# Splitting the last two expert gathers by side, and the final norm's weight applied ahead of its scale

## The diff under test

Two places at the end of the kernel are rewritten.

First, gathers 62 and 63 are each issued as two indirect DMAs of 128 rows of 4 KB. For them `w_experts` is seen as 32768 rows of 1024 floats, and the index is twice the expert's number plus the side. These indices are written by two small DVE instructions in the second half of `route(3)` into a new tile `last_sides`. POOL issues the input rows of 62, the input rows of 63, the output rows of 62, the output rows of 63. DVE goes on waiting for `gathered`, which for these two now stands for the input rows alone; PE waits besides for `second_side` before the matmuls of 62 and of 63.

Second, the final product is taken in two steps. When ACT has squared bank 6, DVE multiplies bank 6 by `fgain` into the free half of `hg` (`y_gained`). When the scale is there, DVE scales the first 288 columns (`F_SPLIT`) and ACT the other 224, each from SBUF to SBUF. Both stores wait for both.

```diff
+F_SPLIT = 288
+SIDES_FROM = PAIRS * TOPK - 2
...
             sp.wait_ge(f_dve, 1)
+            sp.wait_ge(f_act, 1)
             sp.dma_start(out[:, 0:512], hg[0:NQ, 0:512]).then_inc(stored, 16)
...
+            def gather_side(n, side, landed):
+
+                at = n - SIDES_FROM
+                nc.gpsimd.indirect_dma_start(out=rows[:, n % GRING, side, :], out_offset=None, in_=w_experts.rearrange("e (s d) -> (e s) d", s=2),
+                                             in_offset=bass.IndirectOffsetOnAxis(ap=last_sides[:, side, at:at + 1], axis=0)).then_inc(landed, 16)
...
                 if n >= GRING:
                     pool.wait_ge(added, n - GRING + 1)
...
+                else:
+                    gather_side(n, 0, gathered[n % GRING])
+            for n in range(SIDES_FROM, PAIRS * TOPK):
+                gather_side(n, 1, second_side[n - SIDES_FROM])
...
             nc.scalar.activation(rstd[:, KT + 1:KT + 2], sums[:, KT + 3:KT + 4], ACT.Exp, scale=-0.5).then_inc(f_r, 1)
+            act.wait_ge(f_r, 1)
+            act.wait_ge(y_gained, 1)
+            nc.scalar.mul(hg[:, F_SPLIT:512], hg[:, 512 + F_SPLIT:D], rstd[:, KT + 1:KT + 2]).then_inc(f_act, 1)
+            act.wait_ge(f_act, 1)
             act.wait_ge(f_dve, 1)
...
+                if i == PAIRS - 1 and half == 1:
+                    for side in range(2):
+                        nc.vector.tensor_scalar(last_sides[:, side, :], sel[:, half, TOP8 - 2:TOP8], 2.0, float(side), ALU.mult, ALU.add)
...
+            dve.wait_ge(y_squared, 1)
+            dve.wait_ge(dotted, PAIRS * TOPK)
+            nc.vector.tensor_tensor(hg[:, 512:D], ps[:, 6, :], fgain[:, :], ALU.mult).then_inc(y_gained, 1)
+            dve.wait_ge(y_gained, 1)
             dve.wait_ge(f_r, 1)
-            nc.vector.scalar_tensor_tensor(hg[:, 0:512], ps[:, 6, :], rstd[:, KT + 1:KT + 2], fgain[:, :], ALU.mult, ALU.mult).then_inc(f_dve, 1)
+            nc.vector.tensor_scalar(hg[:, 0:F_SPLIT], hg[:, 512:512 + F_SPLIT], rstd[:, KT + 1:KT + 2], None, ALU.mult).then_inc(f_dve, 1)
...
             for n in range(PAIRS * TOPK):
                 last = n == PAIRS * TOPK - 1
+                if n >= SIDES_FROM:
+                    pe.wait_ge(second_side[n - SIDES_FROM], 16)
                 pe.wait_ge(diag_ready, n + 1)
```

More of the change, by code:

```diff
@@ L209, in mixer_peer_kernel @@
         eidx = sb("eidx", [P, PAIRS, TOPK], U32)
+        last_sides = sb("last_sides", [P, 2, PAIRS * TOPK - SIDES_FROM], U32)
         dist = sb("dist", [P, PAIRS, TOPK])
@@ L271, in mixer_peer_kernel @@
             sem(n) for n in ("dist_ready", "exp_ready", "routed", "dotted", "gated", "diag_ready", "added"))
-        h_squared, h_summed, y_squared, y_summed, f_r, f_dve = (
-            sem(n) for n in ("h_squared", "h_summed", "y_squared", "y_summed", "f_r", "f_dve"))
+        h_squared, h_summed, y_squared, y_summed, y_gained, f_r, f_dve, f_act = (
+            sem(n) for n in ("h_squared", "h_summed", "y_squared", "y_summed", "y_gained", "f_r", "f_dve", "f_act"))
+        second_side = [sem(f"second_side{n}") for n in range(PAIRS * TOPK - SIDES_FROM)]
         block = ctx.enter_context(nc.Block())
@@ L450, in _ @@
                     pool.wait_ge(added, n - GRING + 1)
-                nc.gpsimd.indirect_dma_start(out=rows[:, n % GRING, :, :].rearrange("p a d -> p (a d)"), out_offset=None, in_=w_experts,
-                                             in_offset=bass.IndirectOffsetOnAxis(ap=eidx[:, i, k:k + 1], axis=0)
-                                             ).then_inc(gathered[n % GRING], 16)
+                if n < SIDES_FROM:
+                    nc.gpsimd.indirect_dma_start(out=rows[:, n % GRING, :, :].rearrange("p a d -> p (a d)"), out_offset=None, in_=w_experts,
+                                                 in_offset=bass.IndirectOffsetOnAxis(ap=eidx[:, i, k:k + 1], axis=0)
+                                                 ).then_inc(gathered[n % GRING], 16)
+                else:
+                    gather_side(n, 0, gathered[n % GRING])
+            for n in range(SIDES_FROM, PAIRS * TOPK):
+                gather_side(n, 1, second_side[n - SIDES_FROM])
         @block.scalar
```

## The computation

```python
def peer_ffn(x, w_query, sub_keys, w_down, w_up):
    ...
        eidx = jnp.take_along_axis(cidx, sel, axis=-1)
        gate = jax.nn.softmax(top, axis=-1)
        u = jnp.take(w_down, eidx, axis=0)
        act = jax.nn.gelu(jnp.einsum('thkd,td->thk', u, xb).astype(F32), approximate=False)
        vv = jnp.take(w_up, eidx, axis=0)
        return jnp.einsum('thk,thkd->td', (gate * act).astype(xb.dtype), vv)
    ...
def reference(...):
    ...
        h = h + peer_ffn(rmsnorm(h, norm2_w[l]), peer_w_query[l], peer_sub_keys[l], peer_w_down[l], peer_w_up[l])
    return rmsnorm(h, final_norm_w)[:, N_META:]
```

## Where the time went without the edit

| what | value |
|---|---|
| median of 3 runs | 358.79 us (358.08 to 359.29) |
| the profiled execution's own time | 357.52 us |
| its span, first to last instruction of the slowest core | 355.6 us (core 0) |
| spans of the 8 cores | 349.7 to 355.6 us |
| busy share of the span on core 0 | PE 74%, DVE 51%, ACT 29%, POOL 23% |
| q0 (the gathers) | 9216 packets, 67.11 MB, 55.2% of the 16 DMA engines' span |

### Its profile

How to read it: one execution, slowest core, us unless ns; L and a number is a source line. 1 busy time by engine, 2 the same in 40 slices (tenths; PEclk the granted TensorE clock), 3 DMA queues, 4 the chain that set the end, 5 groups by cost and what they waited for, 6 DMA issues and landing times.

```text
span 355.6 us, 3801 instructions; the slowest of 8 cores (349.7 to 355.6 us)
## 1 busy us (share of the span) xinstructions
PE 261.4 (74%) x1412; PEld 133.4 (38%) x1412; DVE 181.7 (51%) x412; ACT 103.3 (29%) x257; POOL 80.2 (23%) x76
## 2 busy tenths in 40 slices
PE   4978799999999999697666653566536566666863
PEld 1436689895899966353100001000101000001210
DVE  1748888244612022899434379543399444343442
ACT  4648350201132213215222224221224221122223
POOL 1002202020000000621843331723323632332000
PEclk9989999999999999879855555855555855555898
DMA  7999845014999995599999999999999999999981
GB/s 194 321 328 344 284 150 211 3 59 131 306 329 325 379 317 199 173 292 330 343 341 348 343 347 341 347 348 287 335 347 340 348 340 343 347 347 340 314 319 30
DMA packets 19469, 101.96 MB, mean 287 GB/s; under 512 B 2261, under 2 KB 2517, under 8 KB 11258
## 3 DMA queue, kind: packets, MB, share of 16 engines
q0 software_dynamic: 9216, 67.11, 55.2%
q1 hardware_dynamic: 10154, 34.47, 29.4%
q10 hardware_dynamic: 80, 0.13, 0.1%
HBM read 101.45 MB, written 0.26 MB: 286 GB/s over the span
## 4 chain that ended last, share of the span: by engine, by line
DMA 41%; PE 35%; DVE 9%; ACT 5%; issue 3%; POOL 3%; SPq 2%; POOLq 0%
DMA rows<-in_w_experts,eidx 37%; PE ps L969 15%; DMA raw<-in_w_blocks 4%; PE ps L1303 3%; POOL rows L451 3%; PE ps L1251 3%; PE ps L990 3%; DVE rows L932 2%; PE ps L1204 2%; PE ps L1163 2%; PE ps L1237 1%; ACT xn_h L490 1%; PE ps L1063 1%; PE ps L1264 1%; SPq L360 1%
## 5 line engine op out<-in xcount | busy, mean ns | idle before, releaser
L1303 PE MATMUL ps<-rows,diag 128*64 128x512 f32 x256 | 106.2, 935 | 71.8 <-ACT diag L649 71.6
L932 DVE SCALAR_TENSOR_TENSOR rows<-rows,hg 128x1024 f32<-128x1024 f32 x64 | 77.6, 1225 | 86.4 <-DMA rows<-in_w_experts,eidx 86.4
L451 POOL DMA_INDIRECT rows<-in_w_experts,eidx x64 | 69.5, 1087 | 181.4 <-PE ps L1303 104.0
L1303 PEld LDWEIGHTS ps<-rows,diag 128*64 128x64 f32 x256 | 17.9, 185 | 159.4 <-ACT diag L649 156.6
L644 ACT ACTIVATE acts<-dots,rstd 128x1 f32<-128x1 f32 x64 | 18.8, 294 | 123.8 <-DVE rows L932 123.8
L425 POOL TENSOR_TENSOR wk_l<-raw,wk_h 128x1024 fp32r<-128x1024 f32 x4 | 9.5, 2381 | 62.1 <-ACT wk_h L497 62.1
L649 ACT ACTIVATE diag<-gmask,acts 128x64 f32<-128x64 f32 x64 | 22.3, 348 | 2.1
L969 PE MATMUL ps<-xt_h,wk_h 128*128 128x272 f32 x64 | 18.8, 294 | 1.6 <-POOL wk_l L425 1.6
L990 PE MATMUL ps<-raw,xq 128*64 128x512 f32 x64 | 17.6, 685 | 2.7 <-DMA raw<-in_w_blocks 2.7
L969 PE MATMUL ps<-xt_h,wk_l 128*128 128x272 f32 x64 | 18.5, 290 | 0.0
L969 PE MATMUL ps<-xt_l,wk_h 128*128 128x272 f32 x64 | 18.4, 287 | 0.0
(11 more groups left out here) (230 smaller groups left out, 404.2 us busy)
## 6 DMA issues: line engine op xcount, KB each, us to landing
raw<-in_w_blocks SPq DMA_DIRECT2D x32, 512.0 KB, 13.5
wv<-in_w_blocks SPq DMA_DIRECT2D x16, 512.0 KB, 10.1
pq<-in_w_blocks SPq DMA_DIRECT2D x8, 512.0 KB, 11.2
xf<-in_x_keys SPq DMA_DIRECT2D x4, 512.0 KB, 8.6
rows<-in_w_experts,eidx POOLq DMA_INDIRECT x64, 23.0
rope<-in_rope SPq DMA_DIRECT2D x1, 544.0 KB, 12.7
ret<-in_ret SPq DMA_DIRECT2D x1, 544.0 KB, 7.5
wg<-in_w_gates SPq DMA_DIRECT2D x1, 256.0 KB, 12.5
```

Source lines behind the costliest of these rows:

```text
L451: nc.gpsimd.indirect_dma_start(out=rows[:, n % GRING, :, :].rearrange("p a d -> p (a d)"), out_offset=None, in_=w_experts, in_offset=bass. ...
L932: nc.vector.scalar_tensor_tensor(rows[:, n % GRING, 0, :], rows[:, n % GRING, 0, :], 1.0, hg[:, :], ALU.mult, ALU.mult, accum_out=dots[:, ...
L1303: ins = nc.tensor.matmul(column_tile(6, half), diag[:, n % DRING, :], rows[:, n % GRING, 1, half * 512:(half + 1) * 512], start=False, sto ...
```

## Timing with the edit

Run time stayed within half a per cent, down by 0.49%.

The changed kernel takes 356.85 us (median of 7 runs) beside 358.79 us for the kernel before; the ratio is 0.9951, with a 95% interval from 0.9936 to 0.9966. That is 1.76 us less (1.2 to 2.3), where 1.6 us were forecast. The slowest core's span went from 355.6 to 354.7 us between the two profiled executions, and their times from 357.52 to 356.70, where 354.0 and 355.9 were forecast; two single executions scatter by more than that.

What follows compares the result with a forecast made beforehand. The prediction took transfers to bound the gather stage, with a serial tail behind the last landing. Gathers 1.3 us plus final product 0.3 us made 1.6 us, from 358.79 to 357.2 us; range 356.2 to 358.7 us.

Steps and rivals of the forecast that it cites:

- What bounds the kernel: Gather stage: bound by transfers; behind the last landing a serial tail of 5.66 us to the stores, then 3.5 us of store.
- Landings of the halves: Gathers 62 and 63: half a gather takes 1.24 us, so four halves land at 342.7, 344.0, 345.2 and 346.46.
- the sign that the prediction set itself: Last gathers: prediction wrong if halves land 1.8 us apart or both at once, or PE finds last rows after unread pair.
- The last landing unmoved: End of gathers: last landing stays near 346.46; smaller packets could cost 0.2 us, which PE's queue hides.
- PE's unread pair as the next limit: PE between gathers 62 and 63: 63's matmuls start at 347.3, 0.8 us after their rows land, 1.2 us earlier than before.
- The table load: ACT behind 63's diagonal: load moves forward to 345.95 to 347.25, so the square can start at 348.42, making 1.3 us.
- The final product: Behind the root: weight product covered, stores start about 0.51 us behind the root instead of 0.78; 0.3 us gained.
- The sum: Whole kernel: 1.3 + 0.3 = 1.6 us less, from 358.79 to 357.2 us, 0.45%.
- Only the final product pays: Rival on the last gathers: four transfers drain together, only 0.3 us gained, 358.5 us; chance 0.20.
- A packet costs the same at half its size: Rival on the last gathers: each half takes 2.49 us, kernel 2.5 us slower, 361.3 us; chance 0.07.
- The larger gain: Rival on the tail: transfers set the end, PE free when last rows land; 2.0 to 2.1 us, 356.7 us; chance 0.10.

Runs made afterwards that it cites:

- e1: The changed kernel with the final product and store waits of the kernel before, so only the gathers split; ratio 0.9978 to the kernel before.
- e2: The kernel before with the final product in two steps and nothing else; ratio 0.9993 to the kernel before.
- e7: The changed kernel with the last 8 gathers each issued as two halves, input rows then output rows; ratio 0.9968 to the kernel before.
- e11: The kernel before with gathers 62 and 63 each issued as two DMAs of 64 partitions with 8 KB rows; 361.88 us in one execution.
- e3: The changed kernel without the unread pair of matmuls between gathers 62 and 63; 355.78 us in one execution, beside a median of 357.94 before.
- e9: The changed kernel with the unread pair between 62 and 63 moved ahead of 62's matmuls; median 355.41 us beside 357.33, ratio 0.9956.
- e4: The changed kernel with one semaphore for DVE's and ACT's shares, so SP waits once before its store; ratio 0.9886 to the kernel before.
- e8: The changed kernel with DVE scaling all 512 columns and ACT none; ratio 0.9962 to the kernel before.
- e5: The changed kernel measured again, with no edit; ratio 0.9965 to the kernel before.
- e10: The changed kernel with the four halves in the order input 62, output 62, input 63, output 63; 357.15 us in one execution.

## Afterwards

### Why the prediction was right, point by point

**What bounds the kernel.** Right: the tail behind the last landing is where the time went, and e1 and e2 show the two halves of the change as independent: each has the same stretches alone as with the other.

**Landings of the halves.** Half right. The output rows of 62 and of 63 land 1.20 to 1.31 us apart on all 8 cores, as forecast. The last two dots were to be 1.2 to 1.3 us apart too; core 5 has 1.30, because DVE was behind there and not because the rows landed so, and the others have 1.7 to 2.4. By the sign that the prediction set itself, half gathers 1.8 us apart, it would be wrong for the input rows. The step took the 2.49 us of core 0's last gathers in the earlier trace rows for the pace of all halves; already before, 61 and 62 are 2.96 us apart on the mean of the cores and 62 and 63 2.62, and the halves with the input rows cost more than their bytes besides. This does not hurt the cover, since the input rows of 63 still land about 2.5 us ahead of its output rows, longer than the 1.97 us they have to cover. It hurts the landing.

**The last landing unmoved.** Wrong: the step allowed 0 to 0.2 us and said that PE's queue hides it. It is 0.6 us later, and PE's queue does not hide it, because it hangs on the landing of 62's output rows, which is later too. The trace shows 0.3 us for each of the two more DMAs in a full queue, and e7 0.14 us: not the nothing that I read out of the spacing of whole gathers. The Trainium skill, page "DMA: Bandwidth & Descriptors", section "Anatomy of one DMA", puts about 2.0 us of fixed time on each DMA, an estimated 4 us for the two more; the trace shows far less than this figure for one DMA alone. Whether it is the number of DMAs or of packets stays open, since e11 did not separate them.

**PE's unread pair as the next limit.** Right as a mechanism, shown by e3 and e9. The size was off in the other direction: 0.54 us behind the landing instead of 0.8. The pair takes 0.86 us of PE's time and not the 1.03 of its row, and the pair of 61 is over when 62's output rows land, or ends with it (core 5), so 62's matmuls start 0.0 to 0.1 us behind them and not 0.2.

**The table load.** Right: square 1.08 us behind the last matmuls' start on all cores, 0.18 us gained of the 0.15 expected.

**The final product.** Weight product 0.69 us (0.684), over 0.15 us before the root; DVE's share 0.37 us (0.35), ACT's 0.48 us (0.47), ACT's store 0.57 us behind the root (0.51). What failed is the step that let both stores start together and land as before. SP's starts 0.42 us later, for its second wait, and just by that the stores no longer collide: 0.46 us gained instead of 0.27. e4 and e8 put both back together and lose 0.2 us.

**The sum.** 1.5 us by the stretches, 1.6 forecast, 1.76 (1.2 to 2.3) measured. That it is so near is partly luck: the later landing (+0.6), which the sum had at nothing, was offset by the shorter wait for PE (-0.3) and by the stores (-0.2). By halves the forecast was 1.3 and 0.3 us, and the stretches show 1.0 and 0.5.

**The rivals.** "Only the final product pays" fell: the four transfers land one behind the other. "A packet costs the same at half its size" fell by e7. The larger gain, with PE no limit, did not come on any core of the changed kernel: it took core 5's 3.12 us between two dots for 1.56 us a half, and the output rows came 1.3 us apart at most. e3 had to take the pair out to free PE. That a core may lose PE's clock in the wait ahead of 62 was no rival, and should have been one: it happened in e5 on one core of eight and on none in the first profile.

### What to carry to other kernels

Behind the last transfer of a stream only the serial tail counts, so split it by what the tail needs when (1.3 us here) and ask for the pieces in that order (0.36 us more), and then look at what each engine has queued between the last two pieces of work. In such a tail read stretches over all cores rather than whole times: here they settle 0.2 us while a run's time scatters by 2. A split transfer in a full queue is cheap, 0.1 to 0.3 us, but not free.

### What the runs showed of the hardware

- Two stores of 128 KB issued at the same moment from two queues: 2.5 and 3.1 us to land. Issued 0.42 us apart: 2.5 and 2.4. The end comes 0.2 us earlier with the stagger.
- A second semaphore wait ahead of SP's store put it 0.42 us later on every core.
- Two 1 MB gathers issued as four halves landed 0.6 us later (8.85 to 9.48 us from the dot of 60), all of it ahead of 63's dot; the order of the halves made no difference to it (9.48 us in e10).
- With two indirect gathers issued as 64 partitions of 8 KB rows each, a stretch that brings 360 GB/s brought 238.
- PE's granted clock fell from 1.00 to 0.50 ahead of the square on one core of eight in each of e3, e5 and e9, each time behind an idle time of 1.8 to 2.1 us; in e3 and e5 a row of four matmuls then took 1.8 to 1.9 us instead of 1.08. But cores kept it behind 2.10 us (core 1 of the kernel before), 2.25 and 2.51 us (e7), and core 5 of the kernel before lost it ahead of the joining matmul behind 0.92 us, where the other cores had the same idle time and kept it; so the last idle time alone does not decide. In the first profile of the changed kernel none fell before the joining matmul.
